# First FFN by sevens: ScalarE copies a gate's second product before it rounds the sums of hidden frames, and rounds two raw blocks of the next weights before both

## The edit

In the six gate units that follow a split pair, ScalarE's order was: copy of product 1, hidden blocks, hidden sums, copy of product 2, raw block 0, copy of product 3, raw blocks 1 and 2. It becomes: copy of product 1, raw blocks 0 and 1, hidden blocks, copy of product 2, hidden sums, copy of product 3, raw block 2. VectorE makes the low parts of raw blocks 0 and 1 right behind its four sums, ahead of the low parts of the hidden blocks and sums; the low part of raw block 2 stays where all three were. Units without `after` keep their order.

```diff
@@ gate_out (VectorE)
                 if split:
-                    raw_lo(u + 1)
+                    raw_lo(u + 1, (2,))
                     sums_lo(u + 1, 0, 2)
                     sums_lo(u + 1, 2, 4)
@@ hid_split (VectorE)
                 dve.tensor_tensor(t4, b21, t2, ALU.subtract).then_inc(hid_sums, 1)
+                raw_lo(unit_of(0, "gate", p + 1) + 1, (0, 1))
                 high, low = hid_b[i]
                 dve.wait_ge(hid_b_hi, q + 1)
@@ seven (ScalarE)
                 if after is not None:
                     act.wait_ge(split_made, SPLIT_PAIRS.index(after) + 1)
                 product_out(quarter(t, 0, 1), g, 0, n, 1)
+                if more:
+                    raw(u, 0, 1)
+                else:
+                    hi_first(u)
                 if after is not None:
                     hid_b_high(after)
-                    hid_t_high(after)
-                if after is None and more:
-                    raw(u, 0, 1)
-                elif not more:
-                    hi_first(u)
                 product_out(quarter(t, 1, 0), g, 1, n, 2)
                 if after is not None:
-                    raw(u, 0)
+                    hid_t_high(after)
                 elif more:
                     raw(u, 2)
                 else:
                     hi_second(u)
                 product_out(quarter(t, 0, 0), g, 0, n, 3)
                 if after is not None:
-                    raw(u, 1, 2)
+                    raw(u, 2)
                 if more:
                     sums_first(u)
                     sums_second(u)
```

## The computation

```python
def swiglu(h, w_gate, w_up, w_down):
    return (jax.nn.silu(h @ w_gate) * (h @ w_up)) @ w_down
...
    for l in range(DEPTH):
        ...
        h = rms_norm(x, pre_ffn_g[l])
        x = x + rms_norm(swiglu(h, w_ffn_gate[l], w_ffn_up[l], w_ffn_down[l]), post_ffn_g[l])
```

## Where the time went without the edit

| | before |
|---|---|
| median of 3 runs | 1362.25 us (1361.93 to 1363.03) |
| the profiled execution, its own time | 1362.24 us |
| its span in the profile | 1360.4 us |
| TensorE (PE) busy | 1331.5 us, 98% |
| VectorE (DVE) busy | 901.1 us, 66% |
| ScalarE (ACT) busy | 545.0 us, 40% |
| GpSimd (POOL) busy | 402.8 us, 30% |
| mean granted TensorE clock | 0.998 |

### Profiler output for the unedited kernel

How to read it: one execution, slowest core, us unless ns; L and a number is a source line. 1 busy time by engine, 2 the same in 40 slices (tenths; PEclk the granted TensorE clock), 3 DMA queues, 4 the chain that set the end, 5 groups by cost and what they waited for, 6 DMA issues and landing times.

```text
span 1360.4 us, 20007 instructions
## 1 busy us (share of the span) xinstructions
PE 1331.5 (98%) x8520; PEld 1252.5 (92%) x8520; DVE 901.1 (66%) x1087; ACT 545.0 (40%) x801; POOL 402.8 (30%) x305
## 2 busy tenths in 40 slices
PE   8999999999999899999999999999999999999998
PEld 6999999999999899998988878999999898999997
DVE  6764687768888886567454556568785565655655
ACT  5213353444352534335434233335344252533434
POOL 1720331335545353114001111033132333323314
PEclk9999999999999999999999999999999999999999
DMA  8221132212223122142342423313222122122223
GB/s 302 72 71 63 63 141 88 67 63 93 63 93 93 63 93 93 63 166 76 127 154 63 147 71 109 139 63 140 78 78 93 62 94 93 63 93 75 83 97 135
DMA packets 89369, 132.04 MB, mean 97 GB/s; under 512 B 2416, under 2 KB 69744, under 8 KB 88512
## 3 DMA queue, kind: packets, MB, share of 16 engines
q1 hardware_dynamic: 83984, 108.04, 24.1%
q0 software_dynamic: 3616, 19.76, 4.0%
q10 hardware_dynamic: 1680, 2.96, 0.6%
HBM read 114.99 MB, written 15.76 MB: 96 GB/s over the span
## 4 chain that ended last, share of the span: by engine, by line
PE 83%; DVE 10%; ACT 4%; issue 2%; POOL 1%; ACTq 0%; DVEq 0%; POOLq 0%
PE ps L730 23%; PE ps L721 12%; PE ps L812 11%; PE ps L910 5%; PE ps L1016 5%; PE ps L1324 4%; PE ps L1029 4%; PE ps L767 4%; PE ps L850 2%; PE ps L1093 2%; DVE wl L1551 1%; PE ps L1037 1%; DVE up L1615 1%; PE ps L867 1%; ACT wh L2194 1%
## 5 line engine op out<-in xcount | busy, mean ns | idle before, releaser
L1386 DVE TENSOR_TENSOR wl<-stage,wh 128x2048 fp32r<-128x2048 f32 x46 | 112.4, 2444 | 58.7 <-ACT wh L2175 31.1
L2758 POOL TENSOR_TENSOR wsum_apart<-stage 128x512 f32<-128x512 f32 x26 | 34.9, 1343 | 350.0 <-DVE wl L1551 192.5
L1540 DVE TENSOR_TENSOR wbl<-stage,wbh 128x512 fp32r<-128x512 f32 x126 | 93.5, 779 | 38.2 <-ACT wbh L2184 37.6
L2166 ACT ACTIVATE wh<-stage 128x2048 fp32r<-128x2048 f32 x39 | 74.4, 1908 | 109.8 <-PE ps L721 69.1
L2184 ACT ACTIVATE wbh<-stage 128x512 fp32r<-128x512 f32 x126 | 73.8, 625 | 62.8 <-PE ps L1016 30.2
L2267 ACT ACTIVATE gate<-ps 128x320 f32<-128x320 f32 x72 | 31.4, 436 | 127.7 <-PE ps L730 90.4
L1551 DVE TENSOR_TENSOR wl<-wsum_apart,wh 128x2048 fp32r<-128x2048 f32 (+1 forms) x27 | 59.6, 2211 | 33.0 <-ACT wh L2194 33.0
L2681 POOL TENSOR_TENSOR small<-small 64x5 f32<-64x5 f32 (+1 forms) x10 | 12.2, 1222 | 198.0 <-DVE small L1401 198.0
L812 PE MATMUL ps<-xh,wh 128*128 128x320 f32 x224 | 70.5, 315 | 0.2 <-DVE wl L1386 0.2
L812 PE MATMUL ps<-xh,wl 128*128 128x320 f32 x224 | 69.2, 309 | 0.0
L812 PE MATMUL ps<-xl,wh 128*128 128x320 f32 x224 | 69.2, 309 | 0.0
(11 more groups left out here) (441 smaller groups left out, 4576.2 us busy)
## 6 DMA issues: line engine op xcount, KB each, us to landing
stage<-w_ffn_gate SPq DMA_DIRECT2D x22, 1024.0 KB, 5.3
stage<-w_ffn_up SPq DMA_DIRECT2D x22, 1024.0 KB, 5.4
stage<-w_ffn_down SPq DMA_DIRECT2D x22, 1024.0 KB, 5.0
stage<-w_in_odd SPq DMA_DIRECT2D x12, 1024.0 KB, 5.2
x_spill<-x POOLq DMA_DIRECT2D x3, 2560.0 KB, 10.3
x<-x_spill SPq DMA_DIRECT2D x3, 2560.0 KB, 10.6
stage<-w_in_even SPq DMA_DIRECT2D x4, 1024.0 KB, 6.9
stage<-w_out_even SPq DMA_DIRECT2D x4, 1024.0 KB, 4.9
```

Source lines behind the costliest of these rows:

```text
L1386: dve.tensor_tensor(wl[:, s].rearrange("p k c -> p (k c)"), stage[:, s, :], f32(wh[:, s].rearrange("p k c -> p (k c)")), ALU.subtract).the ...
L1540: dve.tensor_tensor(of_blocks(vl, u), raw_blocks(u)[j], f32(of_blocks(vh, u)), ALU.subtract)
L2166: act.activation(wsh[:, u % 2, :], flat_stage(u), ACT.Copy).then_inc(w_hi, 1)
L2758: pool.tensor_tensor(s3, a11, a21, ALU.subtract).then_inc(s_sums, 1)
```

## On the chip

The kernel now needs 0.66% less time.

The changed kernel took 1353.59 us (median of 4 executions, 1352.51 to 1353.85), beside 1362.35 us for the kernel before: 8.76 us less. The ratio is 0.9934, with a 95% interval of 0.9917 to 0.9951. Executed again later, beside new executions of the kernel before, it took 1354.57 us beside 1362.56 us, ratio 0.9938 (0.9924 to 0.9952).

What follows compares the result with a forecast made beforehand. The prediction took TensorE, busy 98% of the span, to bound the kernel where the change acts. Six waits shortened by 1.16 us (7.0 us) less 0.9 us given back made 6.1 us, so 1356.2 us, range 1353.8 to 1359.3 us.

Steps and rivals of the forecast that it cites:

- The size of the wait that goes: Six gate units, TensorE's wait for the copy of product 2: 1.16 us less each, 7.0 us in all, about 0.65 stays.
- What is given back: First copy of the up unit, behind VectorE's low parts: TensorE waits some 0.3 us in three of six places, 0.9 us.
- The loss on VectorE that would turn it round: VectorE's queue ends late, next unit waits over 1.2 us for weights in six places: 1364 us; slower by over 0.2%: 0.02.
- The sum: Whole kernel: 7.0 us of waits gone less 0.9 us given back, 6.1 us gained, 1356.2 us.

## Looking back

### Why the prediction was wrong

**What the change did.** Main cause: in six gate units TensorE had waited 1.84 us before product 4 for ScalarE's copy of product 2, and now waits 0.69 us. That gives 6 x 1.16 = 6.96 us, of which three times 0.24 us, 0.72, are given back. These 6.24 us are the larger part of the 8.76 us measured; at full clock on both sides, in a second set of executions, the kernels are 6.46 us apart.

**The size of the wait that goes: right.** The prediction read from the rows that the rounding of the hidden sums (1.16 us of ScalarE's queue) stood ahead of the copy for no need, that 0.65 us would stay, and that the raw blocks fit into ScalarE's idle time. Measured: 1.15 to 1.16 us gone in each unit, 0.69 left, and 0.37 us of ScalarE's 1.40 idle still unused.

**What is given back: right.** It was said that the first copy of the up unit, which hangs on VectorE, would be only 0.8 us earlier, and that TensorE would lose 0.3 us to it in three places. VectorE's low parts end 0.87 us earlier against TensorE's schedule of before (4.08 us earlier in the trace, where product 3 of the gate unit starts 3.21 us earlier), and TensorE loses 0.24 us: the chain from product 4 to product 3 of the up unit takes 12.83 us instead of 12.60.

**The loss on VectorE that would turn it round: did not come, but is near.** The rival was that VectorE's queue would end too late and the next unit wait for its weights. With the copy moved and the raw blocks left where they were, this is what happened: six new waits of 1.4 us and 1366.9 us, 4 us slower than the kernel before (6.5 us slower at full clock on both sides). Two raw blocks in VectorE's idle time, about 1.2 us of work, keep the whole change out of it: its low parts end at 368.8 us, and the next unit's first matmul on record starts at 369.31, with no wait. With the raw blocks moved and the copy not, the time stayed at 1362.91 us beside 1362.82.

**The sum: wrong, by a term that was left out.** The prediction said 6.1 us and 1356.2 us, with 1353.8 us as the lowest time; 1353.59 us were measured, and 1354.57 when executed again. Its sum held only the waits that go and what VectorE gives back, and nothing for TensorE's clock, as if all matmuls of the kernel before ran at full clock. But the profile of before has a stretch of some 3.4 us at half the clock (mean granted clock 0.59 over 286 to 290 us: 2.4 GHz for the first 0.7 us, then 1.2), right behind the first wait of 1.85 us, and it costs about 1.5 us: 84 matmuls took 14.13 us there and 12.60 elsewhere. The profile of the kernel with only the raw blocks moved shows the same 14.13 us at the same place. In the changed kernel the clock stands at 1.00 there. The page before showed it only as a mean clock of 0.998 and as nines in every slice. That it belongs to the order of work is shown by counts: 10 of 10 executions of the changed kernel had a mean clock of 0.999 or 1.000, of the kernel before 11 of 30, and of the kernel with only the raw blocks moved, which keeps the long waits, 3 of 10; of the kernel with only the copy moved, which has no wait over 1.42 us there, 8 of 8. The kernel before took 1359.9 to 1361.8 us at such a clock and up to 1365.7 at 0.995. So the gain is some 6.5 us of schedule and, in the median, about 1.5 us of clock. With 6.24 us of schedule and 1.55 us of clock the sum comes to 1354.6 us, which is the time executed again; the other 1.0 us of the first 8.76 is what two sets of executions of the same changed kernel differ by (1353.59 and 1354.57 us), which is chance as far as the runs show.

The Trainium skill, "TensorE: Matmul & The Clock Gate", section "A second HAM failure mode: psum-queue depth-cycling", tells of a kernel whose short idle times between groups of matmuls, as it cycles through PSUM banks, made the clock go back and forth between its two levels. The trace agrees in part: the waits here are for a PSUM bank to be copied out, and behind one of them, of 1.85 us, the granted clock fell (0.59 over 286 to 290 us). Behind the five others of the same profile it stayed at 1.00.

**What stays open.** The two profiles differ by 0.6 us more than the changed unit and the clock explain. This lies in three norms outside the changed lines, where one operation of VectorE beside an addition of GpSimd takes 0.48 or 1.16 us: 0.48, 1.16 and 1.16 us in the kernel before, 1.16, 0.48 and 0.48 in the changed one, and 1.16, 0.48 and 1.16 in a second profile of the changed one. At the norm that ends layer 0 both profiles of the changed kernel have the short one and the five of other kernels the long one; whether the order of work has a part in that is not shown. Nor is it shown which wait brings the clock down in an execution: with the old order put back in the first unit alone, one profiled execution kept the full clock behind a wait of 1.85 us, while three of its five executions had a lower mean clock.

### What to carry to other kernels

When a copy frees an accumulator for the fastest engine, put it ahead of every rounding that is wanted later, but ask in the same step what the earlier engine will then run into: here the copy alone made the kernel 4 us slower, and only together with work moved into two queues' idle time did it gain 8. Before you subtract a wait, look at the granted clock in short stretches behind it. The clock may fall there, at a cost of its own (1.5 us behind a wait of 1.85 us here), and the page's mean clock of 0.998 hardly shows it. And compare several executions with their clocks before a difference of some microseconds is put down to the schedule.

### What the runs showed of the hardware

VectorE's low part of 128x1024 sums took about 1.2 us when GpSimd was idle and 2.3 us when it ran sums of its own beside it: 2.36 us for two in the kernel with only the raw blocks moved, 3.46 before and after, 4.55 with only the copy moved. GpSimd's operations stretched too, from 1.55 to 2.27 us. So to shift TensorE by 1.16 us against VectorE changed the cost of VectorE's work by up to 1.1 us, without a change to either instruction. The Trainium skill, "GPSIMD Engine Reference", section "1. Specifications", says that GpSimd's SBUF interfaces are shared with VectorE, with contention for VectorE instructions with two SBUF inputs; this instruction has two, and the 1.2 and 2.3 us agree.

Who pays for such a meeting is not fixed. VectorE's `diag` of 64x320 took 1.16 us with GpSimd's addition of 128x320 beside it at 1.11 us, or 0.48 us with the addition at 1.50 us, and at one place the two profiles of the same changed kernel differ in this.

TensorE's granted clock fell to half for about 3.4 us behind a wait of only 1.85 us, in a kernel that keeps it 98% busy. It did so in some executions and not in others: 19 of 30 executions of this kernel had a mean clock under 0.999. With a clock of 0.999 or more it took 1359.9 to 1361.8 us, and up to 1365.7 us at 0.995. The changed kernel, with no such wait before its product 4, spread over 1.1 us in one set of executions and 1.3 in the other.
